# Indirect transfers in another order: late keys together, then values in twelve buffers

**Profiler page.** One profiled execution on the slowest core, in us unless ns is written; L12 is line 12 of the kernel. 1 busy time (PEld: TensorE's weight loads), 2 busy tenths in 40 slices (PEclk: granted clock), 3 DMA queues, 4 the chain that ended last, 5 costly groups with the idle time before them and its releaser, 6 DMA issues.

```text
span 1203.4 us, 16822 instructions
## 1 busy us (share of the span) xinstructions
PE 1102.7 (92%) x6732; PEld 886.9 (74%) x6732; DVE 775.2 (64%) x1580; ACT 311.7 (26%) x633; POOL 178.2 (15%) x187
## 2 busy tenths in 40 slices
PE   5999899999789999978858799999999999989996
PEld 3658797764567743445335489999999999989996
DVE  5297997788799899877743164487676656622220
ACT  2111243121201234432223124323232212322120
POOL 0011210000011223154673300000000000001111
PEclk9999999999899999976887799999999999999998
DMA  9210640204243545254786423222323232223330
GB/s 309 51 70 4 221 151 1 71 1 140 71 173 125 166 157 174 83 156 147 225 266 196 138 60 111 63 71 72 105 71 105 71 106 71 73 73 98 99 99 28
DMA packets 109608, 134.49 MB, mean 112 GB/s; under 512 B 8082, under 2 KB 76589, under 8 KB 108485
## 3 DMA queue, kind: packets, MB, share of 16 engines
q1 hardware_dynamic: 90997, 76.67, 21.0%
q0 software_dynamic: 13184, 45.42, 12.0%
q10 hardware_dynamic: 5349, 11.34, 2.7%
HBM read 127.89 MB, written 5.51 MB: 111 GB/s over the span
## 4 chain that ended last, share of the span: by engine, by line
PE 67%; DVE 19%; ACT 4%; POOL 4%; issue 4%; DMA 1%; ACTq 0%; DVEq 0%
PE G L1268 12%; PE G L1269 12%; PE G L1270 12%; PE G L993 7%; PE G L778 6%; PE G L758 6%; ACT late L2251 2%; POOL vsel L2551 2%; DVE odd_taps L1493 2%; DVE hT L1493 2%; DVE junk L1587 2%; POOL ksel L2551 2%; DVE ksel L1803 1%; PE TB L1017 1%; DVE lgat L1805 1%
## 5 line engine op out<-in xcount | busy, mean ns | idle before, releaser
L1268 PE MATMUL G<-xnH,whi 128*128 128x274 f32 x704 | 205.2, 291 | 1.3 <-DVE aext L1958 0.8
L1269 PE MATMUL G<-xnL,whi 128*128 128x274 f32 x704 | 203.5, 289 | 0.0
L1270 PE MATMUL G<-xnH,wlo 128*128 128x274 f32 x704 | 202.9, 288 | 0.0
L993 PE MATMUL G<-xnT,wring 128*128 128x280 f32 x512 | 137.8, 423 | 8.8 <-ACT sgb L2047 3.7
L1889 DVE TENSOR_TENSOR wlo<-wraw,whi 128x2048 fp32r<-128x2048 f32 (+1 forms) x38 | 76.4, 2011 | 90.9 <-ACT whi L2411 90.2
L1268 PEld LDWEIGHTS G<-xnH,whi 128*128 128x128 f32 x704 | 132.4, 188 | 2.0 <-issue 0.9
L1269 PEld LDWEIGHTS G<-xnL,whi 128*128 128x128 f32 x704 | 133.4, 189 | 0.0
L1270 PEld LDWEIGHTS G<-xnH,wlo 128*128 128x128 f32 x704 | 133.1, 189 | 0.0
L993 PEld LDWEIGHTS G<-xnT,wring 128*128 128x128 f32 x512 | 98.7, 199 | 38.4 <-issue 6.4
L2551 POOL DMA_INDIRECT ksel<-in_cache_k_dram,gather_row x64 | 70.8, 1106 | 333.1 <-DVE gather_row L1755 175.9
L1268 PE MATMUL G<-hfH,whi 128*128 128x274 f32 x352 | 102.6, 291 | 0.0
(11 more groups left out here) (420 smaller groups left out, 2059.5 us busy)
## 6 DMA issues: line engine op xcount, KB each, us to landing
wraw<-in_w_up_dram SPq DMA_DIRECT2D x44, 512.0 KB, 5.1
wring<-in_w_in_dram SPq DMA_DIRECT2D x8, 2048.0 KB, 7.9
wraw<-in_w_down_dram SPq DMA_DIRECT2D x16, 704.0 KB, 4.4
qB<-scr_q SPq DMA_DIRECT2D x32, 256.0 KB, 3.7
wring<-in_w_in_dram ACTq DMA_DIRECT2D x3, 2048.0 KB, 10.2
wring<-in_w_o_dram SPq DMA_DIRECT2D x2, 2048.0 KB, 7.7
toep<-scr_toep SPq DMA_DIRECT2D x1, 2432.0 KB, 15.2
wqi<-in_w_in_dram SPq DMA_DIRECT2D x2, 1024.0 KB, 9.7
```

Source lines behind the costliest of these rows:

```text
L993: last = pe.matmul(out[:, i, 0:b - a], w[:, j, c:c + P], x[:, j, a:b], start=(j == 0), stop=(j == depth - 1))
L1268: pe.matmul(out, w_hi, x_hi, start=start, stop=False)
L1269: pe.matmul(out, w_hi, x_lo, start=False, stop=False)
L1270: return pe.matmul(out, w_lo, x_hi, start=False, stop=stop)
```

**Old kernel.**

| what | value |
| --- | --- |
| time, median of 3 runs | 1202.98 us (1202.98 to 1207.88) |
| profiled execution, its own time | 1205.25 us |
| span of the profiled execution | 1203.4 us |
| TensorE busy | 1102.7 us (92%) |
| VectorE busy | 775.2 us (64%) |
| ScalarE busy | 311.7 us (26%) |
| GpSimd busy | 178.2 us (15%) |
| key transfers, line 2551, busy, count | 70.8 us, 64 |
| value transfers into `vsel`, line 2551, busy, count | 53.3 us, 54 |

**Computes.**

```python
def sparse_attention(q, k_sel, v_sel, key_pos, q_pos, rel_bias):
    rel = q_pos[None, :, None] - key_pos
    bias = jnp.moveaxis(rel_bias[rel_bucket(rel)], -1, 2).astype(jnp.float32)
    logits = jnp.einsum('bqhd,bqkhd->bqhk', q, k_sel).astype(jnp.float32) * ATTN_SCALE + bias
    logits = jnp.where((rel >= 0)[:, :, None, :], logits, -jnp.inf)
    p = jax.nn.softmax(logits, axis=-1).astype(v_sel.dtype)
    return jnp.einsum('bqhk,bqkhd->bqhd', p, v_sel)
...
        idx = indexer_topk(qi, wi, ki_all, qpos, n_keep)
...
        k_sel = jnp.where(is_new, take_rows(k, ni), cache_k[phys, off].astype(k.dtype))
        v_sel = jnp.where(is_new, take_rows(v, ni), cache_v[phys, off].astype(v.dtype))
        return sparse_attention(q, k_sel, v_sel, idx, qpos, rel_bias)
```

**Patch.** The order of the indirect transfers changes: six value tokens, then all keys from token 19 on, then all other values. Before, keys and values took turns from token 21. Values use twelve buffers, the nine of `vsel` and the three of `ksel` once the last key product is done; `VALUE_HOMES` lists the buffer of each value token, and a value transfer waits for the use of the token that had that buffer before. Key product i + 6 is done at step i for i = 10 to 25. Quads 1 to 3 and the steps of the second group's logits move to later steps, and `group_out` of the first group moves from 28 to 29.

```diff
--- before.py
+++ after.py
@@ -501,11 +501,11 @@
     WO_PARTS = 4
     BY_ACT = ("ya", "v", "qs", "ks")
 
-    AT_BIAS, AT_LOGITS = {12: 0, 29: 1}, {13: 0, 29: 1}
-    AT_MAX, AT_WEIGHTS, AT_PROBS, AT_OUT = {14: 0, 30: 1}, {15: 0, 31: 1}, {16: 0, 32: 1}, {28: 0, 39: 1}
-    AT_QUADS = {17: 0, 19: 1, 22: 2, 27: 3, 33: 4, 35: 5, 37: 6, 39: 7}
+    AT_BIAS, AT_LOGITS = {12: 0, 30: 1}, {13: 0, 30: 1}
+    AT_MAX, AT_WEIGHTS, AT_PROBS, AT_OUT = {14: 0, 31: 1}, {15: 0, 32: 1}, {16: 0, 33: 1}, {29: 0, 39: 1}
+    AT_QUADS = {17: 0, 25: 1, 27: 2, 28: 3, 34: 4, 35: 5, 37: 6, 39: 7}
     FIRST_KEYS = 14
-    AT_KEYS = {11: 16, 13: 17, 14: 18, 15: 19, 16: 20, 17: 21, 18: 22, **{a: a + 3 for a in range(20, 29)}}
+    AT_KEYS = {a: a + 6 for a in range(10, 26)}
     AT_LAST_ROW, AT_LAST_MASK = 11, 19
     FIRST_TAKE = 9
 
@@ -524,13 +524,20 @@
 
         return 16 * (i // 16) + 4 * (i % 4) + i % 16 // 4
 
+    VALUE_HOMES = [0, 1, 2, 3, 4, 5, 6, 7, 8, 9, 10, 11] + [3, 4, 5, 0, 1, 2, 9, 10, 11, 6, 7, 8] + [0, 1, 2, 9, 10, 11, 6, 7]
+
     def value_buffer(i):
 
 
-        at, turn = i % 9, i // 9
-        if 3 <= at < 6 and turn >= 2:
-            return ksel[at - 3], s_ksel[at - 3], 32 * (len(range(at - 3, NS, 3)) + turn - 1)
+        at = VALUE_HOMES[i]
+        turn = VALUE_HOMES[:i].count(at)
+        if at >= 9:
+            return ksel[at - 9], s_ksel[at - 9], 32 * (len(range(at - 9, NS, 3)) + turn + 1)
         return vsel[at], s_vsel[at], 32 * (turn + 1)
+
+    def value_before(i):
+
+        return max(j for j in range(i) if VALUE_HOMES[j] == VALUE_HOMES[i])
 
     def tiles(r):
         return P * r, ROWS[r]
@@ -2560,14 +2567,14 @@
         def values(i):
             if i == 0:
                 ready(pool, ("k", NT - 1))
-            if i == 21:
+            if i == 9:
                 pool.wait_ge(S["qk_done"], NS)
             if i == 6:
                 pool.wait_ge(S["nat_trans"], 2 * NT)
                 for buf in range(2):
                     pool.wait_ge(k_stored[buf], 16 * (4 - 2 * buf))
-            if i >= 9:
-                pool.wait_ge(S["pv_used"], i - 8)
+            if i >= 12:
+                pool.wait_ge(S["pv_used"], value_before(i) + 1)
             gather(v_rows, value_buffer(i)[0], value_buffer(i)[1], value_token(i))
 
         for i in range(17):
@@ -2580,12 +2587,9 @@
         ready(pool, ("k", NT - 1))
         for i in range(6):
             values(i)
-        for i in range(19, 21):
+        for i in range(19, NS):
             keys(i)
-        for i in range(21, NS):
-            values(i - 15)
-            keys(i)
-        for i in range(NS - 15, NS):
+        for i in range(6, NS):
             values(i)
```

**Forecast.** A chain through GpSimd's transfers was to set the end: first output unchanged at 633 us, about 2.5 us for one more step before quad 4, tail unchanged; about 2 us more in sum, so 1205 us, range 1197 to 1212 us.

**After the run.** Slower: a run takes 1.0% more time than it did.

The changed kernel took 1216.85 us (median of 10 runs, 1212.17 to 1222.54), the kernel before 1203.34 us (1198.60 to 1211.96, 10 runs): a ratio of 1.0105, 95% interval 1.0077 to 1.0134. The change makes the kernel 1.05% slower, about 12.6 us by that ratio (the two medians differ by 13.5 us). The profiled execution after took 1213.08 us (span 1211.3 us) at a mean granted TensorE clock of 0.947, one of the shortest executions of this kernel, whose clocks go from 0.937 to 0.947. The spans of the two traces differ by 7.9 us, so the traces show that much of the difference; where the other executions lose the rest is in no trace.

A forecast was written before the change was run, and what follows sets the result against it.

The forecast's parts named there:

- a chain: Through GpSimd's transfers to the end: last key product, first output, quad 4 23.7 us later, 14 value transfers, quad 7.
- the fourteen transfers with quad 7 behind them: In the tail: values 25 to 31 still wait for quads 4 and 5, again 14 transfers, so its length stays.
- the waits for keys vanish: In the late steps: the change takes the late waits for keys away, 6.87 us the largest.
- quad 3 takes their place: At the first group's output: it now waits for quad 3, so for values fetched after the keys.
- forecast near 609: Last key product: step 22 delayed by about 4.5 us from 591.8 us; last key done near 609 us.
- forecast 633: First output: after 14 transfers (17.5 us), 3.8 us landing less one issue, some 3.5 us of quad 3; 633 us, unchanged.
- one step more of matmuls for 2.5 us: Between the first group's output and quad 4: one step more of matmuls lies in the way, about 2.5 us.
- The forecast's own way to a slower end: Key steps: the key round trip paces them, the last key slips by 8 us, all passed to the end: 1213 us.
- The 3.5 us that it put on quad 3: Quad 3, ahead of the first group's output: some 3.5 us, a term in the 633 us for that output.

**Why the prediction was wrong.**

The kernel became 1.05% slower (1216.85 us against 1203.34, interval 1.0077 to 1.0134), where 1205 us and no change within 0.5% were forecast. The main cause is the later place of the second group's steps, for the most part through TensorE's clock: between the first group's output and quad 4 (a quad is TensorE's use of the values of four tokens) the clock stood at 0.67 (650 to 660 us) and 0.50 (660 to 670 us), where the kernel before has 1.00 in both. The later steps alone, put into the kernel before, cost 0.63%; taking them back by one step in the changed kernel returned 0.73 of the 1.05 points (per cent of the time before). Matmuls that do nothing, added to the changed kernel in TensorE's waits, put the clock at 1.00 from 620 to 670 us and brought it to 1205.65 us (1.0020, interval 0.9993 to 1.0048). How much of the loss is clock and how much the plain work of one more step is known only roughly, as shown below.

- **What bounds the stretch.** The forecast named a chain: last key product, first group's output, quad 4, fourteen value transfers, quad 7. That held. The trace after has the same chain, and the fourteen transfers with quad 7 behind them kept their length, 28.84 us from their release to the next projection, 28.88 before.
- **Where the gain of the new key order goes.** The forecast said that the waits for keys vanish and that quad 3 takes their place, since values 9 to 15 are fetched only behind the last key product. That held too. The waits for key rows fell from 19.4 to 0.7 us, the last key was done at 611.3 us (forecast near 609), 22.0 us earlier than before, and the first output started at 635.97 us (forecast 633, before 633.29); 1.49 of these 3 us were there at 514 us already. The limit was shared: GpSimd was done with the transfers ahead of value 9 at 612.15 us, 0.8 us behind the last key product. With three value tokens fetched earlier, between the keys, the kernel still took 1217.78 us, as values 9 to 11 wait for the key buffers.
- **The step that failed: one step more of matmuls for 2.5 us.** The forecast put 2.5 us on the extra step between the first output and quad 4 and nothing on the clock. At the upper clock that is about right: such a step took 2.77 us in the kernel before (658.89 to 661.66 us). In the changed kernel the step ahead of quad 4 took 4.97 us (657.30 to 662.27 us), at the lower clock, and what stands behind it slowed as well: the two matmuls ahead of quad 4 took 2.00 us instead of 1.05, and quad 4, up to the transfers that it releases, 3.89 us instead of 2.18. With the part ahead of them 1.36 us shorter, the time from the first output to these transfers grew by 6.27 us (32.19 against 25.92; 4.56 up to quad 4 and 1.71 in it) instead of 2.5. With the added matmuls, the same steps and an output at the same time (635.94 us), the extra step took 2.77 us again and the whole stretch 25.51 us.
- **The loss by the steps alone.** The kernel before with only the later steps of the change, and no other transfer order, took 1210.40 us (1.0063), with the clock at 0.67 from 630 to 660 us. The changed kernel with the first output and the second group's steps one step earlier took 1206.01 us (1.0032), with the clock at 1.00 from 650 to 670 us. Taking the steps back and filling the waits return about the same, 0.73 and 0.85 points of 1.05; they appear to be two ways to the same microseconds, though no run had both.
- **Whether such matmuls help any order.** In the kernel before they gave 0.9974 (0.9943 to 1.0004), 0.26 points, so some 0.6 of the 0.85 points belong to the change. By the half intervals of the ratios (root of the summed squares) that is uncertain by about 0.5 points, so the split is rough. Read the other way, with such matmuls in both, the changed kernel is still 0.46 points slower than the kernel before (1.0020 less 0.9974), uncertain by about 0.4, and with such matmuls the later steps alone still cost the kernel before 0.51 points (1.0025 less 0.9974), with the same uncertainty. That is 5 to 6 us with an uncertainty of 5, and the 2.77 us of one step at the upper clock lie within it. The mean clocks of whole executions fit the clock's part: 0.937 to 0.947 in the changed kernel, 0.949 to 0.962 in the kernel before, 0.953 to 0.965 in the changed kernel with the added matmuls.
- **The forecast's own way to a slower end** was a last key product that slips by 8 us because the round trip of the key buffers paces the steps. It did not slip: it came some 2 us behind the forecast, and VectorE waited for key rows 0.7 us in all.
- **Why the interval was missed.** The forecast's range to 1212 us had no term for the clock, though the trace of the kernel before has it at 0.52 from 630 to 640 us, behind a wait of TensorE of 7.43 us; a term for a level that moves was called for. The 3.5 us that it put on quad 3 are near its length at the lower clock (3.27 us in the changed kernel, 1.92 us with the added matmuls), the 2.5 us for the extra step near that at the upper one, so it priced one chain at two levels without saying so.

What stays open: which wait of TensorE, or which run of short waits, brings the clock down. In the changed kernel the clock falls at about 649 us. Just ahead of that TensorE waits in turn for ScalarE's copies of probabilities and for VectorE, which does the second group's maximum at step 31; in the kernel before that maximum falls on step 30, where TensorE has the next pair's logits to do at the same time. That reading fits both traces, the run with the steps taken back and the run with the later steps alone (its clock falls again at about 648 us, behind the same two waits), but no run changed that one thing by itself, so it is not shown. Open too is what remains without the clock, 0.2% to 0.5% by the run that one compares with. Some of it can be the later output: 2.68 us in the traces, of which 1.49 us were there ahead of the change's first effect. That output is itself unsteady in the kernel before: with its order of transfers the last key product started at 630.89 us in one trace and at 623.90, 627.18 and 628.07 us in those of three variants, so single traces can differ by some us there.

The Trainium skill, "TensorE: Matmul & The Clock Gate", Part 1 (What's actually happening), puts it so that the throttled state is the default and that activity of the engine releases it. The trace agrees as far as it goes: with more work in the waits the clock is 1.00 from 620 to 670 us, without it 0.50 to 0.95 in each of the same five stretches of 10 us. Not every added matmul did that: in the kernel before with such matmuls the clock was 0.50 from 620 to 630 us, with TensorE busy throughout.

**What to carry to other kernels.**

A step that moves by one place can cost more through TensorE's clock than through its own work: here a step of 2.77 us at the upper clock lengthened its stretch of the chain by 6.27 us. So a forecast for a stretch where TensorE often waits needs the granted clock of that stretch beside the durations, and a price for each level. Where a reordering shows a loss that the sum of its terms doesn't explain, matmuls without use in the waits, in the changed kernel and in the one before, tell how much of it is clock, as far as the noise allows: here 0.6 points, uncertain by 0.5.

**What the runs showed of the hardware.**

Adding work made the kernel faster: with matmuls of no use in its waits the changed kernel went from 1216.85 to 1205.65 us (1.0105 to 1.0020). I had not expected that a stretch in which TensorE counts as busy 8.7 of 10 us would run at the lower clock: with the late steps alone the clock was 0.67 in each of the three stretches from 630 to 660 us, with 8.66, 8.76 and 8.72 us busy. Such busy time is in part long because the clock is low (the same logits take 2.05 us instead of 1.12), so a high busy share of TensorE was no sign of the upper level here; in the kernel before with added matmuls it was busy 10.00 of 10 us from 620 to 630 us at 0.50.
